# Transposing the later activation tiles by DMA instead of by TensorE

## What was changed

For supertiles 3 to 7 the transposes are DMA transposes from SBUF to SBUF, issued by SP, one for each tile of 128 rows. The norm and the transposes of these supertiles are taken out of `rest` and listed one supertile earlier, ahead of `k_unit` in the main loop. Seven operations get another `lag`: the scaling of x, the copy out of PSUM (the supertiles that keep it), the logarithm of the softmax sums, the gate product, the first step of mixing, the residual sum, and the square for the final norm (whose `lag` was 15).

```diff
+DMA_FROM = 3
@@ semaphores
+        d_t = [sem(f"d_t{i}") for i in range(4)]
@@ norm_apply, supertiles from 2
-                     reads=[("x", slot), ("rs", tt)], writes=[("xn", tt)], t=1070)
+                     reads=[("x", slot), ("rs", tt)], writes=[("xn", tt)], t=1070, lag=-5)
@@ transposes
             norm_apply(st, tt)
+            if st >= DMA_FROM:
+                S.op("sp", lambda e: e.dma_start_transpose(out=xT[:, st % 2, :, tt * 128:(tt + 1) * 128], in_=xn[:, tt, :]),
+                     reads=[("xn", tt)], writes=[("xT", st % 2, tt)], dsem=d_t[tt], nbytes=720000, t=1250)
+                return
             b = Bank()
...
             S.op("dve", lambda e: e.tensor_copy(out=xT[:, st % 2, :, tt * 128:(tt + 1) * 128], in_=pt()),
-                 reads=[b], writes=[("xT", st % 2, tt)], t=650)
+                 reads=[b], writes=[("xT", st % 2, tt)], t=650, lag=-15)
@@ values: the logarithm
-            S.op("act", lnop, reads=[bd_, "esink_col"], writes=[("LR", lb)], t=1160, table="exp")
+            S.op("act", lnop, reads=[bd_, "esink_col"], writes=[("LR", lb)], t=1160, table="exp", lag=-15)
@@ mixing: gate product, and the first step behind the matmul
-                     reads=[("uT", jj), ("zsT", jj)], writes=[("gate", jj)], t=420, port=True)
+                     reads=[("uT", jj), ("zsT", jj)], writes=[("gate", jj)], t=420, port=True, lag=40)
-                    reads=[banks[jj], "c_lng", ("Cmat", jj)], writes=[("sgt", sg)], t=690)
+                    reads=[banks[jj], "c_lng", ("Cmat", jj)], writes=[("sgt", sg)], t=690, lag=-40)
@@ project: residual sum, square
-                     writes=[yk if len(hs) > 1 else yk + hs], t=640 * len(hs))
+                     writes=[yk if len(hs) > 1 else yk + hs], t=640 * len(hs), lag=-5)
-                     reads=[yk], writes=[("xn", sq), ("fs", ys)], t=1230, lag=15)
+                     reads=[yk], writes=[("xn", sq), ("fs", ys)], t=1230, lag=40)
@@ rest(st), nx = st + 1, at all four tiles
-            if nx < NS:
+            if nx < min(NS, DMA_FROM):
                 norm_stats(nx, [0])
                 transposes(nx, 0)
@@ main loop
             scores(n + 2)
             values(n + 1)
+            if st + 2 < NS and st + 2 >= DMA_FROM:
+                for tt in range(4):
+                    norm_stats(st + 2, [tt])
+                    transposes(st + 2, tt)
             k_unit(nx)
```

## The computation

```python
# x: (8, 4096, 1024) f32; one layer
h = rmsnorm(x, norm_g)
proj = h @ w_in + b_in                                  # 1024 -> 2816
q, k, v, z_a, u_s, v_s, z_s = split(proj, (512, 128, 128, 512, 512, 512, 512))
attn = banded_sink_attention(q, k, v, sinks) * silu(z_a)   # causal window of 128, 8 q heads on 2 kv heads
u_s, v_s = gelu(u_s), gelu(v_s)
sgu = chunked_spatial_gating(u_s, v_s, ...) * silu(z_s)    # u * (tril(W_s) LN(v) + b) in chunks of 128
x = x + concat(attn, sgu) @ w_out + b_out
return rmsnorm(x, final_norm_g)
```

## The kernel as it stood

| | before |
|---|---|
| time, median of 3 | 524.8 us (524.64 to 524.87) |
| the profiled execution: its time, and its span on the slowest core | 523.72 us, 522.2 us |
| spans of the 8 cores | 518.0 to 522.2 us |
| busy: PE / DVE / ACT / POOL | 501.6 / 348.1 / 389.5 / 179.8 us |
| chain that ended last | PE 84%; DMA 4%; SPq 3%; DVE 3%; issue 3%; ACT 1% |
| DMA moved | 79.07 MB, mean 151 GB/s |

### One profiled run, no edit

The page is one execution under the profiler, slowest core; times in us unless marked ns, Lnnn a source line. Parts: engine busy times, 40 slices in busy tenths (PEclk is TensorE's granted clock), DMA queues, the critical chain, the costliest instruction groups (busy, mean ns, idle before and its releaser), DMA issues.

```text
span 522.2 us, 9983 instructions; the slowest of 8 cores (518.0 to 522.2 us)
## 1 busy us (share of the span) xinstructions
PE 501.6 (96%) x3080; PEld 235.6 (45%) x3080; DVE 348.1 (67%) x620; ACT 389.5 (75%) x745; POOL 179.8 (34%) x270
## 2 busy tenths in 40 slices
PE   8699999998999999999999999999999999999994
PEld 4257444444444544445444454445443453443441
DVE  1666985868555866558755876558665587658676
ACT  3576997689789686859869596895868666779852
POOL 1101356433432513434224331435134332444241
PEclk9799999999999999999999999999999999999998
DMA  7999596967337670467406761176404660152054
GB/s 208 326 333 306 182 150 119 232 193 234 137 138 175 201 195 7 132 193 181 142 1 202 175 200 71 66 196 183 122 1 127 196 162 1 41 161 42 1 161 161
DMA packets 23667, 79.07 MB, mean 151 GB/s; under 512 B 3392, under 2 KB 3776, under 8 KB 23616
## 3 DMA queue, kind: packets, MB, share of 16 engines
q1 hardware_dynamic: 17424, 59.27, 32.2%
q0 software_dynamic: 5760, 18.88, 21.0%
q10 hardware_dynamic: 432, 0.30, 0.2%
HBM read 63.75 MB, written 16.78 MB: 154 GB/s over the span
## 4 chain that ended last, share of the span: by engine, by line
PE 84%; DMA 4%; SPq 3%; DVE 3%; issue 3%; ACT 1%; POOL 0%; DVEq 0%; POOLq 0%; ACTq 0%
PE pb L461 42%; PE pb L676 20%; PE pb L525 9%; DMA x_t<-x 4%; PE pb L593 3%; PE pb L495 3%; PE pb L558 2%; PE pb L434 2%; SPq L369 2%; PE pb L638 2%; SPq L325 1%; DVE y_t L686 1%; PE pb L597 1%; PE pb L541 1%; DVE x_t L715 1%
## 5 line engine op out<-in xcount | busy, mean ns | idle before, releaser
L461 PE MATMUL pb<-xT,w_in_bf 128*128 128x512 bf16 x1088 | 249.1, 383 | 2.3 <-DVE xT L437 2.2
L461 PEld LDWEIGHTS pb<-xT,w_in_bf 128*128 128x128 bf16 x1088 | 103.8, 99 | 131.5 <-issue 18.2
L676 PE MATMUL pb<-w_out_bf,mixT 128*128 128x512 bf16 x448 | 101.1, 379 | 2.2 <-DVE y_t L686 1.2
L320 ACT ACT_TABLE_LOAD x56 | 71.8, 1283 | 2.3 <-POOL ones L339 1.3
L566 ACT ACTIVATE PT<-pb 128x512 bf16<-128x512 f32 x126 | 64.3, 603 | 10.2 <-PE pb L558 10.2
L676 PEld LDWEIGHTS pb<-w_out_bf,mixT 128*128 128x128 bf16 x448 | 43.2, 98 | 56.5 <-issue 5.5
L571 POOL TENSOR_SCALAR_AFFINE_SELECT PT<-PT 128x512 bf16<-128x512 bf16 x62 | 39.9, 664 | 65.1 <-ACT PT L566 65.0
L612 POOL TENSOR_TENSOR LR<-LR,zaT 128x512 f32<-128x512 f32 x32 | 39.4, 1231 | 66.1 <-ACT LR L610 66.0
L698 ACT ACTIVATE xn_bf<-y_t 128x1024 bf16<-128x1024 f32 x27 | 28.8, 1068 | 41.1 <-DVE y_t L686 38.8
L525 PE MATMUL pb<-w_in_bf,xT 128*128 128x512 bf16 x224 | 51.5, 379 | 0.0
L686 DVE TENSOR_TENSOR y_t<-pb,x_t 128x512 f32<-128x512 f32 x54 | 34.8, 685 | 24.7 <-PE pb L676 24.7
(11 more groups left out here) (83 smaller groups left out, 615.9 us busy)
## 6 DMA issues: line engine op xcount, KB each, us to landing
x_t<-x SPq DMA_DIRECT2D x56, 512.0 KB, 5.6
x_t<-bout_bc POOLq DMA_DIRECT2D x32, 512.0 KB, 7.0
out<-y_t SPq DMA_DIRECT2D x27, 512.0 KB, 2.9
x_t<-w_in SPq DMA_DIRECT2D x4, 512.0 KB, 10.4
y_t<-w_in SPq DMA_DIRECT2D x4, 512.0 KB, 16.2
mixT<-w_in SPq DMA_DIRECT2D x4, 512.0 KB, 13.9
w_out_bf<-w_out POOLq DMA_DIRECT2D x8, 256.0 KB, 10.6
out<-x_t SPq DMA_DIRECT2D x4, 512.0 KB, 2.8
```

The lines of the kernel that those rows point to most:

```text
L320: return engine.activation(out=dmy[:, warmed[0]:warmed[0] + 1], in_=dmy[:, 0:1], func=func)
L461: ins = e.matmul(pbank[b.i][:], lhsT=w_in[:, k, col:col + 128], rhs=xT[:, st % 2, k, :], start=(k == 0), stop=(k == 7))
L676: ins = e.matmul(pbank[banks[hf].i][:], lhsT=mx[:, ec, tt * 128:(tt + 1) * 128], rhs=w_out[:, ec, hf * 512:(hf + 1) * 512], start=(ec == 0 ...
```

## A guess before measuring

The prediction took TensorE as the bound between the load phase and the last supertile. From 524.8 us it took 10 us for the transposes and added 2 us for friction, giving 517.0 us, range 513.5 to 525.0.

## On the chip

The kernel now needs 1.2% less time.

| | before | after |
|---|---|---|
| time, median of 4 | 524.72 us | 518.3 us (517.17 to 518.85) |
| ratio | 1 | 0.9881 (95%: 0.9865 to 0.9897) |
| the profiled execution, and its span on the slowest core | 523.72 us, 522.2 us | 518.85 us, 517.0 us |
| the same core: TensorE busy; rest of the span | 501.6 us; 20.6 us | 493.3 us; 23.7 us |

TensorE is busy 8.3 us less and idle 3.1 us more, which gives the 5.2 us by which the profiled spans differ; these are two executions on different cores, so a microsecond between them means little. Taken over the six cores whose traces hold every matmul, the medians are 6.6 us less busy and 1.0 us more idle.

A forecast was written before the change was run, and what follows sets the result against it.

The forecast's parts named there:

- The bound: Between load phase and last supertile: TensorE, busy 59.77 us per 60 us window, is the bound; time it saves is saved.
- VectorE's 20 copies fewer: Copies of transposes on VectorE: 20 of 0.69 us go, off the path; their PSUM banks are an uncounted bonus.
- The size of the saving: TensorE's transposes of five supertiles: 20 groups of eight at 0.45 to 0.61 us, so 9 to 12 us.
- The DMA transposes: Supertiles 3 to 7: each one to two loads of 5.6 us, four take 22 to 45 us, inside a 60 us round.
- The feared chain: Transposes well over 10 us delay ScalarE's square, holding up PSUM banks: +15 us against 9 saved, 531 us; slower 0.16.
- The friction: New order and waits on the fourth row of xn: about 2 us given back.

## Looking back

### Why the prediction was right

**The cause.** The kernel became 6.4 us faster (524.7 to 518.3 us, ratio 0.9881) because TensorE no longer does the transposes of 20 tiles, and TensorE's time sets the end. It was shown both ways with the order of the queues untouched: giving the changed kernel 160 idle transposes on TensorE took it to 527.53 us, which is 8.7 us slower by the ratios to the old kernel (1.0047 and 0.9881); leaving 140 of the old kernel's transposes out took it from 525.15 to 519.16 us, as fast as the changed kernel.

**The bound.** The forecast said that TensorE, busy 59.8 of each 60 us, is the bound, and that its time comes off one to one. That held nearly: 9.0 us put back cost 8.7 us, and of 7.8 us left out of the old kernel 6.0 came off. VectorE's 20 copies fewer were forecast to be worth nothing and were: the old kernel kept them in the run with 140 transposes left out, and it has the same ratio.

**The size of the saving.** It was forecast as 9 to 12 us, from 0.45 to 0.61 us for a group of eight transposes. The low end is right. In the trace of the old kernel the next matmul starts 0.45 us after a group's first, 9.0 us for 20 groups; the 0.61 us are the group's busy time, which counts the end of its last matmul, during which the next one already runs. Put back, the groups cost 8.7 us, 0.44 us each.

**The DMA transposes.** The forecast had no row for them, bounded each by one to two loads of 512 KB, 5.6 to 11 us, and held the round of 60 us to be long enough. They landed after 3.4 us (median; the longest 8.9), and replacing each by a transfer of 32 bytes a partition changed nothing clear of noise (0.9888 against 0.9881). The feared chain, in which ScalarE's square waits for the last transpose, did not come about: all the idle time before these squares is put down to VectorE, and on the slowest cores it fell from 37.1 us to 23.4 us between 120 and 480 us.

**The friction: a fair number without a mechanism.** The forecast took 10 us off 524.8 us and gave about 2 us back for the new order and for waits, which made 517 us; measured were 518.3 us. The changed kernel with the transposes' time put back takes 527.53 us beside 525.15 us for the old kernel, the same matrix work, so the new order, with the DMA transposes in it, costs 2.4 us (1.5 to 3.4 by the interval). Of these, 1.9 us are idle time of TensorE behind 390 us (10.3 us instead of 8.4), and 0.8 us are gained between 100 and 390 us. That the number came out was luck, since the forecast worked it out from nothing and treated the offsets as a detail, and they decide. With DMA transposes and the old offsets the kernel takes 526.75 us, ratio 1.0021: the whole gain lost. The largest place there is one where VectorE does 5.5 us of gating work ahead of two masks that TensorE needs, so that TensorE waits 2.63 us on every core; on six of eight cores the granted clock falls there as well, and on the slowest one eight matmuls take 3.45 us instead of 1.90. The new offsets in the old kernel, on the other hand, cost 11 us (537.1 us, ratio 1.0211). They suit only the order that comes with the DMA transposes: their job is to keep what the removal gains, not to add to it. That they add nothing beyond that is seen from the old kernel's old order, in which leaving out the transposes reached the same time.

**What stays open.** Which of the seven offsets does the work was not tried, nor DMA transposes at the old place in the list, so what the earlier place is worth is not known. Which operation makes the 1.9 us of idle time behind 390 us was not isolated, and some 1.3 us of the 2.4 us have no place in the traces.

### What to carry to other kernels

Where one engine is full at its full clock, work moved off it comes off the end at its throughput cost, from the start of a group to the start of what follows (0.45 us for a group of eight here), and not at the busy time that a profile adds up for short groups (0.61 us). When one core's trace shows a loss, look at the same place on the others: a wait that every core has belongs to the order, a fall of the clock on one core may not. When an edit makes a planner reorder the queues, test the edit with the order held still as well: here the order was worth between nothing and 18 us with the same matrix work, more than the edit itself. Settings tuned for one graph of work belong to that graph: apart, each half of this change was useless (1.0021) or harmful (1.0211), and only together did they give 0.9881.

### What the runs showed of the hardware

Behind a wait of TensorE of 2 to 2.6 us the granted clock fell to 1.2 GHz on some cores and not on others, with the same kernel in the same execution. After 2.63 us of waiting, which all eight cores had, it fell on six; on the slowest the next 5 us ran at a mean of 0.66, and eight matmuls took 3.45 us, 1.90 us on a core whose clock stayed. After 1.97 us it fell on one core of eight, where sixteen matmuls took 5.30 us and not 3.61. So a wait cost its own length everywhere, and on these two slowest cores 1.5 and 1.7 us more for the clock. The Trainium skill, "TensorE: Matmul & The Clock Gate", section "HAM oscillation — how this bites in real kernels", describes a loop in which every wait for a transfer leaves the matmuls behind it at the low clock; the waits there are longer, and these traces agree only in part, since here it followed some of the waits, with the numbers above.

A DMA transpose of 128 rows of 1024 bf16 from SBUF to SBUF held the SP queue for 1.3 us and landed 3.4 us after its issue, sooner than a plain load of 512 KB (5.3 us), which is twice its size, although it is cut finely: packets under 512 bytes rose from 3392 to 24512 with 20 of them, and the mean DMA share of a window was 0.65, and 0.52 with tiny transfers in their place. The kernel's time did not show the difference (ratios 0.9881 and 0.9888).
